# Second feed-forward phase: own buffers for the carried rows, four states loaded first, six state halves between down rows

### What does this kernel compute?

```python
x = x + 0.5 * rmsnorm(swiglu(rmsnorm(x, n_ffn1_pre), ffn1_wg, ffn1_wu, ffn1_wd), n_ffn1_post)
x = x + rmsnorm(mixer(x), n_mix_post)
x = x + 0.5 * rmsnorm(swiglu(rmsnorm(x, n_ffn2_pre), ffn2_wg, ffn2_wu, ffn2_wd), n_ffn2_post)

def swiglu(x, wg, wu, wd):
    return (jax.nn.silu(x @ wg) * (x @ wu)) @ wd
# in the mixer, for each sample sequence (one chunk):
#   y_off     = C . h0, scaled by exp(acs)
#   new state = chunk_decay * h0 + sum over the chunk of B (x) (decay * dt * x)
```

### What does the change do?

`HALVES` names the steps in which halves are worked: steps 22 to 25 stand for the place after down row 0 to 3. Twelve halves lie in tile 0's gate and up steps, two after its down rows 2 and 3; fourteen in tile 1's steps, four after its down rows 0 to 3. The new state of those six goes to PSUM banks named by `STATE_BANK`. The carried rows get six buffers of their own (in `EX` and `HS`), whose stores are issued one at a time at steps 3, 5, 8, 11, 14 and 17; the loads of `EX` for the first two rows move from step 2 to step 19, behind those stores. States 0 to 3 are all loaded at step 0.

```diff
--- before.py
+++ after.py
@@ -265,7 +265,8 @@
     Q["STT"] = [F["XMB"], XMO]
     a = Arena(206592, 210688)
     Q["SBF"] = [a.get([128, 1024], BF16) for _ in range(2)]
-    RO = [x.bitcast(F32) for x in Q["STT"] + Q["SBF"]]
+    hsf = F["HS"].rearrange("p a b -> p (a b)").bitcast(F32)
+    RO = [F["EX"][0][:, 0:512], F["EX"][0][:, 512:1024], F["EX"][1][:, 0:512], F["EX"][1][:, 512:1024], hsf[:, 0:512], hsf[:, 512:640]]
     RWG = [Arena(o).get([128, 8, 256], BF16) for o in (81920, 57344, 65536, 16384)]
     RWU = [Arena(o).get([128, 8, 256], BF16) for o in (86016, 61440, 69632, 53248)]
     a = Arena(206592, 210688)
@@ -285,10 +286,11 @@
     STRI, SSA_, SNEG, SSEL = (SC[:, 0:64], SC[:, C_SSA - C_STRI:C_SSA - C_STRI + 64],
                               SC[:, C_SNEG - C_STRI:C_SNEG - C_STRI + 256], SC[:, C_SSEL - C_STRI:C_SSEL - C_STRI + 16])
 
-    HALVES = [(0, f) for f in (3, 4, 6, 7, 9, 10, 12, 13, 15, 16, 18, 19, 20, 21)] + [(1, f) for f in range(1, 22) if f % 6]
+    HALVES = ([(0, f) for f in (3, 4, 6, 7, 9, 10, 12, 13, 15, 16, 18, 20)] + [(0, 24), (0, 25)]
+              + [(1, f) for f in (1, 2, 4, 5, 7, 8, 10, 11, 13, 14, 16, 17, 19, 20)] + [(1, 22 + s) for s in range(4)])
     NH = 32
-    HALVES = HALVES[:NH]
     HALF_AT = {p: k for k, p in enumerate(HALVES)}
+    STATE_BANK = [{(0, 24): 0, (0, 25): 2, (1, 22): 2, (1, 23): 4, (1, 24): 0, (1, 25): 2}.get(p, 4) for p in HALVES]
     MERGE_AT = {(2, 5 + 2 * dc): dc for dc in range(8)}
 
     UNITS = [(t, g) for t in PT for g in range(8)] + [(ST, g) for g in range(8)]
@@ -304,6 +306,7 @@
     SDT_STEP = 34
 
     CARRIED = [("ssc", q) for q in range(4)] + [("src", 0), ("srh", 0)]
+    ROW_OUT_AT = (3, 5, 8, 11, 14, 17)
     PSTATE_STEP = 34
 
     def rpair(t, s):
@@ -378,7 +381,7 @@
     S0d = [Progress(nc, "state_full%d" % i, table, 16) for i in range(4)]
     SOd = [Progress(nc, "state_stored%d" % i, table, 16) for i in range(4)]
     PSd = Progress(nc, "prompt_state_stored", table, 16)
-    ROd = [Progress(nc, "row_out%d" % i, table, 16) for i in range(4)]
+    ROd = [Progress(nc, "row_out%d" % i, table, 16) for i in range(6)]
 
     def xm_of(r):
 
@@ -526,6 +529,8 @@
                         mix_T(ph, FT[t][si - 2])
                     if t < 3 and si == 3 and len(FT[t + 1]) > 4:
                         ffn_T(ph, FT[t + 1][4])
+                    if ph and t < 2:
+                        sample_work(t, 22 + si)
             mix_T(ph, FT[3][-2])
             mix_T(ph, FT[3][-1])
 
@@ -882,7 +887,7 @@
             xdd = XSs[0:64, :].rearrange("p (g q r) -> p g r q", g=8, r=2)
             pe.wait_ge(*DVEd.at("sbm", k))
             for hq in range(2):
-                p = bank(4 + hq, (DVEd, ("sst", k, 2 * hq + 1)))
+                p = bank(STATE_BANK[k] + hq, (DVEd, ("sst", k, 2 * hq + 1)))
                 for hi in range(4):
                     c = 4 * hq + hi
                     ins = pe.matmul(p[:, hi * 128:(hi + 1) * 128], xdd[:, 4 * h + c // 2, c % 2, :], Q["BM"][h][0:64, (c // 2) * 128:(c // 2 + 1) * 128],
@@ -1072,6 +1077,8 @@
                         ev_n(FT[t + 1][4])
                     if s >= 2 and s - 2 <= n - 3:
                         ev_m(FT[t][s - 2])
+                    if ph and t < 2:
+                        sample_work(t, 22 + s)
                 sqd(FT[t][n - 1])
             ev_m(FT[3][-2])
             sqx(FT[3][-1])
@@ -1402,10 +1409,10 @@
 
         def turn_out(n, what, q):
             a.wait_ge(*PEd.at("rowp", what, q))
-            if n >= 4:
-                a.wait_ge(*ROd[n % 4].at(n - 4))
+            if n == 0:
+                a.wait_ge(*PLd.at("yrgu", NU - 1))
             c, w = (128, 128) if what == "srh" else (96, 512)
-            a.activation(out=RO[n % 4][0:c, 0:w], in_=BANK[(4, 5, 7)[n % 3]][0:c, 0:w], func=AF.Copy).then_inc(*ACTd.up(("row", what, q)))
+            a.activation(out=RO[n][0:c, 0:w], in_=BANK[(4, 5, 7)[n % 3]][0:c, 0:w], func=AF.Copy).then_inc(*ACTd.up(("row", what, q)))
 
         def carried_y(k):
             h, b = k % 2, k // 2
@@ -1430,9 +1437,7 @@
             if (t, fc) in HALF_AT:
                 k = HALF_AT[(t, fc)]
                 a.wait_ge(*PEd.at("sttp", k))
-                if k < 2:
-                    a.wait_ge(*ROd[k].at(4 + k))
-                else:
+                if k >= 2:
                     a.wait_ge(*PEd.at("yo", k - 2))
                 a.activation(out=Q["STT"][k % 2], in_=BANKB[7], func=AF.Copy).then_inc(*ACTd.up(("stt", k)))
                 if k:
@@ -1859,7 +1866,7 @@
                 if g % 2 == 0:
                     v.wait_ge(*PEd.at("stp", k, g // 2))
                 s = Q["S"][k % 4][:, 2 * g:2 * g + 2, :].rearrange("p a b -> p (a b)")
-                v.scalar_tensor_tensor(out=s, in0=s, scalar=SCDA[:, 4 * h + g, b:b + 1], in1=BANK[4 + g // 2][:, (g % 2) * 256:(g % 2) * 256 + 256],
+                v.scalar_tensor_tensor(out=s, in0=s, scalar=SCDA[:, 4 * h + g, b:b + 1], in1=BANK[STATE_BANK[k] + g // 2][:, (g % 2) * 256:(g % 2) * 256 + 256],
                                        op0=ALU.mult, op1=ALU.add).then_inc(*DVEd.up(("sst", k, g)))
 
         def sample_work(t, fc):
@@ -2283,10 +2292,7 @@
         def cast_state(k):
             if k == 0:
                 g.wait_ge(*PEd.at("px", NU - 1))
-                g.wait_ge(*ROd[2].at(2))
-            elif k == 1:
-                g.wait_ge(*ROd[3].at(3))
-            else:
+            elif k > 1:
                 g.wait_ge(*PEd.at("sttp", k - 2))
             g.wait_ge(*S0d[k % 4].at(k))
             g.tensor_copy(Q["SBF"][k % 2], Q["S"][k % 4].rearrange("p a b -> p (a b)")).then_inc(*PLd.up(("sbf", k)))
@@ -2570,6 +2576,14 @@
             q.wait_ge(*PEd.at("sp2", 6 + half))
             q.dma_start(out=WOs[half], in_=OSCR[half]).then_inc(*MRd[half].up(("so", half)))
 
+        def half_moves(t, fc):
+            if (t, fc) in HALF_AT:
+                k = HALF_AT[(t, fc)]
+                if k:
+                    state_store(k - 1)
+                if 4 <= k + 2 < NH:
+                    state_load(k + 2)
+
         def ffn2():
             for t in range(4):
                 for fc in range(22):
@@ -2577,29 +2591,22 @@
                         ring_load(11 * t + fc // 2 + 3) if t or fc > 0 else None
                     if t == 0 and fc == 0:
                         q.wait_ge(*DVEd.at("xnb", 1, 3))
-                        state_load(0)
-                        state_load(1)
+                        for k in range(4):
+                            state_load(k)
                         q.wait_ge(*XBOd.now())
                         q.wait_ge(*PEd.at("syp", 7))
                         q.dma_start(out=F["NW"][1], in_=nv[5:6, :].partition_broadcast(128).rearrange("p a b -> p (a b)")).then_inc(*NWd.up(("post",)))
-                    if t == 0 and fc < 2:
-                        for n in range(3 * fc, 3 * fc + 3):
-                            row_out(n, *CARRIED[n])
+                    if t == 0 and fc in ROW_OUT_AT:
+                        n = ROW_OUT_AT.index(fc)
+                        row_out(n, *CARRIED[n])
                     if t == 0 and fc == 2:
                         q.wait_ge(*PLd.at("yrgu", NU - 1))
                         nx_load(1, FT[1][0])
-                        ex_load(1, FT[0][0])
-                        ex_load(1, FT[0][1])
                     elif t and t < 3 and fc == 2:
                         nx_load(1, FT[t + 1][0])
                     if t == 0 and 4 <= fc < 15:
                         wd_load(fc - 4)
-                    if (t, fc) in HALF_AT:
-                        k = HALF_AT[(t, fc)]
-                        if k:
-                            state_store(k - 1)
-                        if k + 2 < NH:
-                            state_load(k + 2)
+                    half_moves(t, fc)
                     if t == 2 and fc == 0:
                         state_store(NH - 1)
                     if t == 2 and fc == 1:
@@ -2618,6 +2625,11 @@
                             sample_merge_load(dc + 2)
                         else:
                             sample_out_load(dc - 6)
+                    if t == 0 and fc == 19:
+                        for n in range(6):
+                            q.wait_ge(*ROd[n].at(n))
+                        ex_load(1, FT[0][0])
+                        ex_load(1, FT[0][1])
                     if fc == 19 and t < 3:
                         nx_load(1, FT[t + 1][1])
                     if fc == 19 and t:
@@ -2634,6 +2646,7 @@
                         ex_load(1, FT[t][s])
                     if s >= 1:
                         x_store(1, FT[t][s - 1])
+                    half_moves(t, 22 + s)
                 x_store(1, FT[t][n - 1])
 
         def state_factors():
@@ -2650,7 +2663,7 @@
 
         def row_out(n, what, c):
             q.wait_ge(*ACTd.at("row", what, c))
-            rows, sem = RO[n % 4], ROd[n % 4]
+            rows, sem = RO[n], ROd[n]
             if what == "srh":
                 for k in range(8):
```

### What does the profiler show before the change?

The page is one execution under the profiler, slowest core; times in us unless marked ns, Lnnn a source line. Parts: engine busy times, 40 slices in busy tenths (PEclk is TensorE's granted clock), DMA queues, the critical chain, the costliest instruction groups (busy, mean ns, idle before and its releaser), DMA issues.

```text
span 2656.5 us, 49358 instructions; the slowest of 8 cores (2636.0 to 2656.5 us)
## 1 busy us (share of the span) xinstructions
PE 2237.5 (84%) x14454; PEld 1170.5 (44%) x14454; DVE 1419.4 (53%) x2286; ACT 1280.3 (48%) x2380; POOL 852.7 (32%) x1509
## 2 busy tenths in 40 slices
PE   5889896994877789987999789986876799999898
PEld 2334443442444444544555445543433344545444
DVE  1132322224788787787787878786444334442312
ACT  2122322123777677776777777776654223322211
POOL 4221212112665454453444444443221011120100
PEclk9999998997998899998999999988987899999999
DMA  9984555457996456564443453244554967949331
GB/s 177 167 142 75 109 80 99 73 105 126 145 151 151 95 120 159 121 158 139 138 127 103 132 183 102 93 146 164 204 199 135 306 211 227 286 155 320 112 112 56
DMA packets 292564, 391.80 MB, mean 147 GB/s; under 512 B 126688, under 2 KB 225120, under 8 KB 286752
## 3 DMA queue, kind: packets, MB, share of 16 engines
q1 hardware_dynamic: 135648, 324.09, 36.5%
q0 software_dynamic: 156656, 64.56, 22.5%
HBM read 401.83 MB, written 98.04 MB: 188 GB/s over the span
## 4 chain that ended last, share of the span: by engine, by line
PE 40%; DVE 18%; DMA 12%; issue 12%; ACT 9%; POOL 4%; SPq 3%; DVEq 1%; ACTq 0%; another core or an unknown queue 0%; POOLq 0%
PE bank L489 7%; PE bank L492 7%; PE bank L521 5%; DVE arena L1562 5%; PE bank L541 4%; DMA o_sss<-arena 3%; DVE arena L1609 2%; PE bank L687 2%; DMA arena<-wd 2%; PE bank L715 2%; PE bank L697 2%; ACT arena L1217 1%; PE bank L557 1%; PE bank L705 1%; DMA arena<-mscr 1%
## 5 line engine op out<-in xcount | busy, mean ns | idle before, releaser
L1562 DVE SCALAR_TENSOR_TENSOR arena<-arena 128x512 f32<-128x512 f32 (+1 forms) x600 | 449.0, 748 | 91.6 <-ACT arena L1117 22.2
L541 PE MATMUL bank<-arena 128*128 128x512 bf16 (+1 forms) x1920 | 414.6, 366 | 62.7 <-ACT arena L1117 19.8
L1531 DVE TENSOR_TENSOR arena<-arena,bank 128x512 bf16<-128x512 f32 x176 | 120.8, 687 | 519.3 <-PE bank L492 482.7
L489 PE MATMUL bank<-arena 128*128 128x512 bf16 x1408 | 356.0, 399 | 40.5 <-DVE arena L1501 9.4
L492 PE MATMUL bank<-arena 128*128 128x512 bf16 x1408 | 338.6, 384 | 0.0
L1053 ACT ACTIVATE arena<-bank 128x512 f32<-128x512 f32 x176 | 104.5, 597 | 438.1 <-PE bank L489 433.5
L521 PE MATMUL bank<-arena 128*128 128x512 bf16 (+1 forms) x1320 | 290.4, 379 | 0.6 <-DVE arena L1862 0.6
L541 PEld LDWEIGHTS bank<-arena 128*128 128x128 bf16 x1920 | 166.9, 103 | 244.2 <-issue 110.6
L489 PEld LDWEIGHTS bank<-arena 128*128 128x128 bf16 x1408 | 135.0, 101 | 201.4 <-issue 69.5
L492 PEld LDWEIGHTS bank<-arena 128*128 128x128 bf16 x1408 | 140.1, 100 | 174.6 <-issue 14.9
L521 PEld LDWEIGHTS bank<-arena 128*128 128x128 bf16 (+1 forms) x1320 | 128.8, 99 | 148.8 <-issue 1.6
(11 more groups left out here) (273 smaller groups left out, 3969.0 us busy)
## 6 DMA issues: line engine op xcount, KB each, us to landing
arena<-uscr SPq DMA_DIRECT2D x160, 512.0 KB, 6.0
arena<-w2s SPq DMA_DIRECT2D x88, 512.0 KB, 7.8
arena<-mscr SPq DMA_DIRECT2D x32, 1280.0 KB, 7.9
arena<-x SPq DMA_DIRECT2D x48, 512.0 KB, 5.3
x<-arena SPq DMA_DIRECT2D x32, 512.0 KB, 6.1
arena<-sss SPq DMA_DIRECT2D x32, 512.0 KB, 8.8
o_sss<-arena SPq DMA_DIRECT2D x32, 512.0 KB, 9.6
arena<-xp SPq DMA_DIRECT2D x30, 512.0 KB, 5.2
```

Source lines behind the costliest of these rows:

```text
L489: ins = pe.matmul(pg[:, :], WG[:, k, o:o + 128], F["XNT"][:, k, :], start=k == 0, stop=k == 7)
L541: ins = pe.matmul(p[:, 0:t.T], slot[:, k * 256 + off:k * 256 + off + 128], X[:, k, 0:t.T], start=k == 0, stop=k == 7)
L1531: v.tensor_tensor(out=F["HT"][:, fc, :], in0=F["SG"][fc % 2], in1=BANK[2 * (fc % 2) + 1][:, :], op=ALU.mult).then_inc(*DVEd.up(("ht", ph, ...
L1562: v.scalar_tensor_tensor(out=xc[:, 0:T_], in0=wk[:, kk * sh:kk * sh + T_], scalar=PF[:, base + kk:base + kk + 1], in1=xc[:, 0:T_], op0=ALU ...
```

### How fast was the old version?

| quantity | value |
|---|---|
| time, median of 3 runs | 2766.52 us (2655.0 to 2783.65) |
| profiled execution, its time | 2657.62 us |
| profiled execution, span of its slowest core | 2656.5 us (all cores 2636.0 to 2656.5) |
| TensorE matmul busy | 2237.5 us (84%) |
| VectorE busy | 1419.4 us (53%) |
| ScalarE busy | 1280.3 us (48%) |
| DMA issued by SyncE (queue q1) | 324.09 MB, 36.5% of 16 engines' span |

### What was predicted before the run?

TensorE was taken to be bound by the arrival of states in the second feed-forward phase's gate and up steps. 15 + 6 - 2 = 19 us off 2655.0 us gave 2636 us, range 2618 to 2654.

### Faster or slower?

New time over old: 0.9964, so close to no change.

Over 18 runs the changed kernel took 2653.15 us in the median (lowest 2641.42) against 2658.39 us (lowest 2649.45) for the kernel before. The ratio of the two is 0.9964 with a 95% interval of 0.9952 to 0.9977, so 9.6 us less by the ratio (2658.4 x 0.0036). Some runs of either kernel fell into a state in which the cores of a die are slower, and those (all above 2700 us here) are left out of the ratio.

What follows compares the result with a forecast made beforehand.

Steps and rivals of the forecast that it cites:

- 15 us of waits for states gone: Gate and up steps, tiles 0 and 1: 15 of TensorE's 25.4 us of waits for state casts go.
- 6 us of TensorE's clock regained: Second feed-forward phase: half of the estimated 12.7 us lost to TensorE's lowered clock comes back, counted as 6 us.
- What bounds the gate and up steps of tiles 0 and 1, the arrival of states: Second feed-forward phase: TensorE is bound by arriving states, waiting 25.4 us for casts, DMA mostly 0.93 to 0.98 busy.
- The 9.3 us wait for the third half's state goes with early loads and own buffers: States 2 and 3, loaded ahead of the small row stores, remove TensorE's longest cast wait, 9.3 us.
- Six halves out of the saturated stretches: Six halves, 1 MB of loads and stores each, leave the saturated stretches; their products, 1.5 us a half, only move.
- Less 2 us of new waits between down rows: Between down rows: 2 us lost to longer ScalarE and VectorE chains and PSUM banks shared with rows.
- the opposite case: Between down rows: six halves each wait some 6 us for norm and bank; 36 us against 21 won, 2670 us.
- Tile 2 and later unchanged: Tile 2 and later stay as they are, so nothing is given back there.

Runs made afterwards that it cites:

- the two kernels with the wait removed: Changed kernel with other PSUM banks for the half after down row 2, ratio 0.9939; changed kernel with row 1's norm before the next tile's row, ratio 0.9923.

### Why was the prediction wrong?

The prediction was 2636 us, 19 us less than the 2655 us it started from: 15 us of waits for states gone, 6 us of TensorE's clock regained, 2 us lost between the down rows. The kernel took 2653.15 us in the median against 2658.39 us for the kernel before, 9.6 us less by the ratio. The median lies inside the stated range of 2618 to 2654 us, at its upper end, but the gain was about half of what was forecast. The direction was right and the size was not.

The change gains because states arrive earlier and six halves leave the stretches in which DMA is saturated: the gate and up steps became 29.0 us shorter. The main cause that so little of it is left: in two tiles the new state worked after down row 2 is given PSUM banks that row 1's down product still occupies, and row 1's norm, which frees them, stands in ScalarE's program behind a square that waits 8.9 us for a load of the next tile's row. TensorE waits 10.8 us for it (mean of eight cores), and in 15 of the 16 places (two tiles, eight cores) it runs at half clock for a while afterwards. With row 1's norm put ahead of the next tile's row on three engines, and nothing else changed, the two stages of down rows fell from 51.6 and 51.5 us to 43.7 and 45.2 us and the ratio to the kernel before from 0.9964 (0.9952 to 0.9977) to 0.9923 (0.9894 to 0.9952, two runs).

- **What bounds the gate and up steps of tiles 0 and 1, the arrival of states: right.** TensorE waited there for casts of states, and the casts for their loads (176.2 us of GpSimd's time in the kernel before), with DMA 0.93 to 0.98 busy in most of the stretch. These steps became 29.0 us shorter (mean of the cores). Six halves' products, about 1.3 us each or 8 us, were only moved, so 21 us were gained, as the 15 us of waits and 6 us of clock had it. The split was less good: the waits for the cast fell by 11.4 us (25.3 to 13.9) and all waits of TensorE in these steps by 13.3 us, and the rest, nearly 8 us, is what the clock gave back. That the sum fits so closely is partly luck.
- **The 9.3 us wait for the third half's state goes with early loads and own buffers: right.** With these alone that wait is gone, the steps of tile 0 fell from 125.4 to 118.7 us and the time by 8.0 us.
- **Six halves out of the saturated stretches: right as to the steps, but not as an addition.** Alone it also brought tile 0's steps to 118.8 us. The two together brought 108.6 us, 16.8 us where the single gains add up to 13.3.
- **"Less 2 us of new waits between down rows": this is the term that was mis-sized.** It measured 14.5 us: the stages of down rows grew by 22.5 us, of which 8 us are the moved products. Of the 14.5 us, 10.8 us are the wait for row 1's banks and the rest is mostly the slow clock behind it (row 3's first 22 products took 6.2 to 7.6 us in tile 0, and 4.91 us at the full rate). With row 1's norm put first the growth was 8.3 us, so about 14 of the 14.5 us went. The sum then is 21 - 14.5 = 6.5 us over these stages. The mechanism was named (a longer chain and shared banks), and the opposite case priced it at 6 us for each of six halves; in fact two of the six pay, at about 7 and 4 us, and four pay nothing. The time at which row 1's norm ran before, 2197 us, 15 us after its products ended, was in the trace, and the half in tile 0 was to want its banks after 10.
- **Tile 2 and later unchanged: nearly.** Tile 2's steps took 103.0 us against 100.7, 101.6 and 102.1 in the two kernels with the wait removed, and 101.0 with the six halves moved alone. The cause of these 2 us is open.

With the six halves moved and the rest left as it was, the kernel took 7.2 us more than before (ratio 1.0027); with the loads and buffers alone, 8.0 us less, against 9.6 us less with both. So the loads and buffers alone give about the measured gain. Added to them, the moved halves about broke even, because what they saved in the steps was spent again in the waits between the down rows.

The Trainium skill bears on two links. Its page "TensorE: Matmul & The Clock Gate", in Part 1, says that a gate passes half or all of the 2.4 GHz clock's pulses, depending on how busy the array has been. The trace agrees: after the 5.73 us wait four 128x512 products took 1.87 us, and elsewhere eight of them took 1.89 us. Its page "PSUM — Partial Sum Buffer", section "PSUM bank collisions raise a hardware error", says that the hardware does not hold back one engine while another uses a bank, so the program has to. The trace agrees in that the wait is one of the program's semaphores, released by VectorE's norm; no run here shows a collision.

### What carries over to other kernels?

When work is put into a gap, cost it by the chain that frees what it borrows, not by the length of the work: look up in the old trace when the bank or buffer was last read, counted from the start of the stage, and compare that with the moment when the new user wants it. A late reader that nobody waits for shows no wait in the old profile and can become the critical path with the first new user. If the reader is late because it is queued behind an unrelated load in an in-order program, swapping the two can cure it. Here that was worth 10.9 us by the ratios, as much again as the whole change, though from two runs with an interval that only touches the changed kernel's.

### What did the runs show of the hardware?

A short idle spell of TensorE can cost more than its length. In the changed kernel (core 6) a wait of 2.22 us at 2111.56 us was followed by eight 128x512 products in 3.43 us instead of 1.89 us, while one of 1.72 us at 2214.50 us was not followed by any slow product. Over rows 2 and 3 of tile 0 the granted clock was 0.84 with the waits (core 6, 33 us) and 1.00 where row 1's norm came first (core 1 of that kernel, 23.5 us). So of the 9.5 us between them about 6 were wait (5.73 + 1.08 + 0.22 less the 0.90 that is left without them), and the rest is mostly the lower clock, half rate for a part of row 3: the 21 products after the wait took 1.87 + 5.55 us where 22 take 4.91 at the full rate.
